# The last two experts' outputs stay on chip, with their work in another order

**Profile.** The page is one execution under the profiler, slowest core; times in us unless marked ns, Lnnn a source line. Parts: engine busy times, 40 slices in busy tenths (PEclk is TensorE's granted clock), DMA queues, the critical chain, the costliest instruction groups (busy, mean ns, idle before and its releaser), DMA issues.

```text
span 849.6 us, 11119 instructions
## 1 busy us (share of the span) xinstructions
PE 825.1 (97%) x3821; PEld 682.6 (80%) x3821; DVE 572.1 (67%) x651; ACT 450.5 (53%) x458; POOL 79.1 (9%) x74
## 2 busy tenths in 40 slices
PE   9999999999999999999999999979999999999984
PEld 8788788888888888888888888868888888888752
DVE  4887434434458984522454788978999889999547
ACT  4555434434566663423242434657888688886620
POOL 1000000100000000000000002621112111120140
PEclk9999999999999999999999999999999999999997
DMA  7242325553333333335324744799999999999552
GB/s 219 72 115 83 96 78 158 192 171 99 99 93 101 87 91 109 92 95 167 120 85 168 277 158 189 234 384 388 368 383 377 391 390 381 384 382 386 187 216 99
DMA packets 112338, 173.48 MB, mean 204 GB/s; under 512 B 7525, under 2 KB 90126, under 8 KB 100534
## 3 DMA queue, kind: packets, MB, share of 16 engines
q1 hardware_dynamic: 106342, 159.80, 53.3%
q0 software_dynamic: 5968, 13.32, 4.1%
HBM read 163.49 MB, written 16.82 MB: 212 GB/s over the span
## 4 chain that ended last, share of the span: by engine, by line
PE 87%; DVE 5%; DMA 2%; issue 2%; POOL 2%; ACT 1%; DVEq 0%; ACTq 0%; POOLq 0%
PE psA L650 7%; PE psA L651 7%; PE psA L652 7%; PE psB L651 6%; PE psB L650 6%; PE psB L652 6%; PE psA L839 5%; PE psA L837 5%; PE psA L838 5%; PE psB L862 3%; PE psB L863 3%; PE psB L864 3%; PE psD L650 2%; PE psD L652 2%; PE psD L651 2%
## 5 line engine op out<-in xcount | busy, mean ns | idle before, releaser
L1484 DVE TENSOR_TENSOR elo<-est,ehi 128x2048 fp32r<-128x2048 f32 x96 | 214.7, 2287 | 23.6 <-ACT ehi L1118 23.6
L1118 ACT ACTIVATE ehi<-est 128x2048 fp32r<-128x2048 f32 x96 | 178.1, 1914 | 16.5 <-DMA est<-in_w_exp_gate_dram 8.0
L1274 DVE TENSOR_TENSOR wlo<-wst,whi 128x1024 fp32r<-128x1024 f32 (+1 forms) x76 | 95.1, 1251 | 92.4 <-ACT whi L957 91.3
L957 ACT ACTIVATE whi<-wst 128x1024 fp32r<-128x1024 f32 (+1 forms) x76 | 81.9, 1078 | 72.3 <-PE psB L652 30.6
L837 PE MATMUL psA<-ehi,xe_hi 128*128 128x512 f32 x256 | 101.4, 396 | 0.6 <-DVE elo L1484 0.6
L839 PE MATMUL psA<-ehi,xe_lo 128*128 128x512 f32 x256 | 99.9, 390 | 0.0
L838 PE MATMUL psA<-elo,xe_hi 128*128 128x512 f32 x256 | 99.7, 389 | 0.0
L650 PE MATMUL psB<-xT_hi,whi 128*128 128x512 f32 x208 | 81.0, 390 | 0.0
L652 PE MATMUL psB<-xT_hi,wlo 128*128 128x512 f32 x208 | 80.9, 389 | 0.0
L651 PE MATMUL psB<-xT_lo,whi 128*128 128x512 f32 x208 | 80.9, 389 | 0.0
L837 PEld LDWEIGHTS psA<-ehi,xe_hi 128*128 128x128 f32 x256 | 48.3, 189 | 10.1 <-issue 0.7
(11 more groups left out here) (328 smaller groups left out, 1514.7 us busy)
## 6 DMA issues: line engine op xcount, KB each, us to landing
est<-in_w_exp_gate_dram SPq DMA_DIRECT2D x32, 1024.0 KB
est<-in_w_exp_up_dram SPq DMA_DIRECT2D x32, 1024.0 KB, 7.8
est<-in_w_exp_down_dram SPq DMA_DIRECT2D x32, 1024.0 KB, 9.1
wst<-in_w_in_dram SPq DMA_DIRECT2D x60, 512.0 KB, 3.9
wst<-in_w_branch_r_dram SPq DMA_DIRECT2D x8, 640.0 KB, 4.4
ys<-zero POOLq DMA_DIRECT2D x8, 512.0 KB, 2.9
wst<-in_w_branch_a_dram SPq DMA_DIRECT2D x8, 512.0 KB, 3.5
o_st<-in_w_out_dram SPq DMA_DIRECT2D x8, 512.0 KB, 4.5
```

The source lines that it names most:

```text
L957: A(whi[p][:, 0:K, :], wst[p][:, 0:K, :], ACT.Copy).then_inc(w_hi, 1)
L1118: A(ehi[s][:], est[s][:], ACT.Copy).then_inc(gu_hi if s < 4 else d_hi, 1)
L1274: V.tensor_tensor(wlo[p][:, 0:K, :], wst[p][:, 0:K, :], whi[p][:, 0:K, :], ALU.subtract).then_inc(w_lo, 1)
L1484: V.tensor_tensor(elo[s][:], est[s][:], ehi[s][:], ALU.subtract).then_inc(gu_lo if s < 4 else d_lo, 1)
```

**Starting point.**

- time, median of 3 runs: 852.89 us (852.64 to 853.67)
- the profiled execution: time, span: 851.28 us, 849.6 us
- TensorE busy over the span: 825.1 us (97%)
- stretch 800.15 to 809.60 us: PE busy, granted clock: 9.45 of 9.45 us, 1.00
- stretch 809.60 to 820.19 us: PE busy, granted clock: 8.34 of 10.59 us, 0.84
- stretch 829.00 to 849.60 us: PE busy, DVE busy: 8.60 and 16.82 of 20.60 us

**Computes.**

```python
def grouped_moe(x, w_router, b_router, w_gate, w_up, w_down):
    gates = shared_group_router(xt, w_router, b_router).astype(x.dtype)   # two of 16 per token
    for e in range(N_EXPERTS):
        h = jax.nn.silu(xt @ w_gate[e]) * (xt @ w_up[e])                  # (512,1024)@(1024,512), twice
        out = out + gates[:, e:e + 1] * (h @ w_down[e])                   # (512,512)@(512,1024)
...
moe = grouped_moe(x, ...)
x = layer_norm(DN_ALPHA * x + moe, ln2_g[l], ln2_b[l])
```

**Modification.** Expert 14's y is no longer scattered to device memory: like 15's it stays on chip in two parts (`prev_hi`, `prev_lo`), placed by a one-hot matrix `prev_by`. Expert 13 is now the last whose scatter the loads of `yg` wait for, and they are issued once the gate product of 15 is done, in buffers of their own for each tile; the norm's weights are loaded behind them. PE's order becomes: gate and up of 15, first half of 14's down product, transposes of 15, second half of 14's down, down of 15 (from weights and hidden parts in buffers of their own). POOL adds `x1` to one slot of a tile, DVE adds the other slot, and PE has one identity product and two one-hot products a tile. DVE's order of the last norm's work changes for the first tile. The branches for `more > 0` blocks, which this input does not enter, are cut here.

```diff
@@ -205,11 +205,18 @@
         last_hi = at("last_hi", 72, [P, D], F32R)
         last_lo = at("last_lo", 92, [P, D], F32R)
         last_by = at("last_by", 104, [P, S], F32R)
-        ln2_gb = at("ln2_gb", 162, [P, 2, D])
+        ln2_gb = at("ln2_gb", 0, [P, 2, D])
+        dl_hi = [at(f"dl_hi{n}", 16 + 8 * n, [P, 4, DF], F32R) for n in range(2)]
+        dl_lo = [at(f"dl_lo{n}", 32 + 8 * n, [P, 4, DF], F32R) for n in range(2)]
+        h15_hi = at("h15_hi", 158, [P, KF, P], F32R)
+        h15_lo = at("h15_lo", 160, [P, KF, P], F32R)
+        prev_hi = at("prev_hi", 162, [P, D], F32R)
+        prev_lo = at("prev_lo", 166, [P, D], F32R)
+        prev_by = [at(f"prev_by{t}", o, [P, P], F32R) for t, o in enumerate([202.5, 203.5, 204, 205.5])]
         chosen_by = at("chosen_by", 152, [P, 2, TT, P], BF16)
         first_by = at("first_by", 150, [P, TT, P])
 
-        yg = at("yg", 0, [P, 2, TT, D])
+        yg = [[at(f"yg{n}{t}", o + 4 * n, [P, D]) for t, o in enumerate([48, 56, 64, 96])] for n in range(2)]
 
         pairs = [ctx.enter_context(nc.psum_tensor(f"ps{n}", [P, 2, S], F32)) for n in "CDAB"]
         psC = pairs[0:2]
@@ -481,26 +491,34 @@
             for s in (4, 5):
                 load_expert(sp, NE - 1, s)
 
+            def load_pair(t, landed):
+                for n in range(2):
+                    sp.dma_start(yg[n][t][:], ys[n * S + t * P:n * S + (t + 1) * P, :]).then_inc(landed, 16)
+
+            sp.wait_ge(y_stored[0], (NE // 2 - 1) * 16)
+            sp.wait_ge(y_stored[1], (NE // 2 - 2) * 16)
+            sp.wait_ge(more_stored, 16)
+            sp.wait_ge(gu_used, 4 * NE - 2)
+            for t in range(TT):
+                load_pair(t, got[t])
             sp.wait_ge(plan_done, 2)
...
+            sp.wait_ge(gu_used, 4 * NE)
+            sp.wait_ge(more_stored, more * 16 + 16)
             for n, v in enumerate((ln2_g, ln2_b)):
                 sp.dma_start(ln2_gb[:, n, :], v.to_broadcast([P, D])).then_inc(ln2_landed, 16)
-
-            for p in range(2):
-                sp.wait_ge(y_stored[p], (NE // 2 - 1) * 16)
-            sp.wait_ge(gu_used, 4 * NE)
-            sp.wait_ge(more_stored, more * 16 + 16)
-            for t in range(TT):
-                for n in range(2):
-                    sp.dma_start(yg[:, n, t, :], ys[n * S + t * P:n * S + (t + 1) * P, :]).then_inc(got[t], 16)
             for t in range(TT):
                 sp.wait_ge(out_ready, t + 1)
-                sp.dma_start(out2[t * P:(t + 1) * P, :], yg[:, 0, t, :]).then_inc(stored, 16)
+                sp.dma_start(out2[t * P:(t + 1) * P, :], yg[0][t][:]).then_inc(stored, 16)
             sp.wait_ge(stored, 16 * TT)
 
 
@@ -556,7 +574,7 @@
                 pool.wait_ge(y_evac, b * 2 + 2)
                 pool.indirect_dma_start(out=ys, out_offset=bass.IndirectOffsetOnAxis(ap=idx, axis=0),
                                         in_=yb[b % 2][:], in_offset=None, bounds_check=ROWS - 1,
-                                        oob_is_err=False).then_inc(y_stored[b % 2] if b < NE - 2 else more_stored, 16)
+                                        oob_is_err=False).then_inc(y_stored[b % 2] if b < NE - 3 else more_stored, 16)
 
             pool.wait_ge(x1_stored, 16 * TT)
             for e in (1, 2):
@@ -576,8 +594,11 @@
                 gather(b, lists[:, b, 0:1].bitcast(U32))
                 if b >= 4:
                     scatter(b - 4, lists[:, b - 4, 1:2].bitcast(U32))
-            for b in range(NE - 4, NE - 1):
+            for b in range(NE - 4, NE - 2):
                 scatter(b, lists[:, b, 1:2].bitcast(U32))
+            for t in range(TT):
+                pool.wait_ge(got[t], 32)
+                nc.gpsimd.tensor_tensor(yg[0][t][:], yg[0][t][:], x1[:, t, :], ALU.add).then_inc(pre_done, 1)
             pool.wait_ge(plan_done, 2)
             more = pool.value_load(plan[0:1, 7:8], min_val=0, max_val=BLOCKS - NE)
             with pool.If(more > 0):
@@ -849,11 +867,11 @@
                                   hb[:].rearrange("p (c k) -> p k c", k=KF)[:, k, :], ident[:])
                 mm.then_inc(h_t, 1)
 
-            def down(b, first=False):
+            def down(b, first=False, parts=range(2)):
                 pe.wait_ge(h_l, b + 1)
                 if not first:
                     pe.wait_ge(y_evac, b * 2)
-                for s in range(2):
+                for s in parts:
                     pe.wait_ge(d_lo, b * 2 + (s + 1))
                     for q in range(2):
                         k = 2 * s + q
@@ -910,34 +928,53 @@
                 turn(2 * i, 1, xe_landed[1], i * 16 + 16)
                 turn(2 * i + 1, 0, xe_landed[0], i * 16 + 16)
             turn(NE - 2, 1, xe_landed[1], NE // 2 * 16)
-            gate_up(NE - 1, parts=range(2))
-            down(NE - 2)
-            gate_up(NE - 1, parts=range(2, 4))
+            def last_down():
+                pe.wait_ge(h_l, NE)
+                for s in range(2):
+                    pe.wait_ge(d_lo, NE * 2 - 1 + s)
+                    for q in range(2):
+                        k = 2 * s + q
+                        for n in range(2):
+                            at_k = 2 * q + n
+                            pe.matmul(psA[n], h15_hi[:, k, :], dl_hi[s][:, at_k, :], start=(k == 0), stop=False)
+                            pe.matmul(psA[n], h15_hi[:, k, :], dl_lo[s][:, at_k, :], start=False, stop=False)
+                            mm = pe.matmul(psA[n], h15_lo[:, k, :], dl_hi[s][:, at_k, :], start=False,
+                                           stop=(k == KF - 1))
+                    mm.then_inc(d_used, 1)
+
+            gate_up(NE - 1)
+            down(NE - 2, parts=range(1))
             hidden_t(NE - 1)
-            down(NE - 1)
+            down(NE - 2, parts=range(1, 2))
+            last_down()
             pe.wait_ge(plan_done, 2)
             more = pe.value_load(plan[0:1, 7:8], min_val=0, max_val=BLOCKS - NE)
             with pe.If(more > 0):
-                pe.wait_ge(last_l, 2)
+                pe.wait_ge(last_l, 4)
...
 
             for t in range(TT):
-                pe.wait_ge(pre_done, t + 1)
-                if t == TT - 1:
-                    pe.wait_ge(y_evac, (more + NE) * 2)
+                pe.wait_ge(pair_done, t + 1)
+                if t == 2:
+                    pe.wait_ge(y_evac, NE * 2)
+                    pe.wait_ge(last_l, 4)
+                for h in range(2):
+                    pe.matmul(pairs[t][:, h, :], ident[:], yg[0][t][:, h * S:(h + 1) * S], start=True, stop=False)
+                if t == 0:
+                    pe.wait_ge(last_listed, 2)
                     pe.wait_ge(last_l, 2)
                 for h in range(2):
-                    for n in range(2):
-                        pe.matmul(pairs[t][:, h, :], ident[:], yg[:, n, t, h * S:(h + 1) * S],
-                                  start=(n == 0), stop=False)
-                if t == 0:
-                    pe.wait_ge(last_listed, 1)
-                    pe.wait_ge(last_l, 2)
+                    for part in (prev_hi, prev_lo):
+                        pe.matmul(pairs[t][:, h, :], prev_by[t][:], part[:, h * S:(h + 1) * S], start=False, stop=False)
                 for h in range(2):
+                    if t == 0:
+                        pe.wait_ge(last_l, 3 + h)
                     for part in (last_hi, last_lo):
                         mm = pe.matmul(pairs[t][:, h, :], last_by[:, t * P:(t + 1) * P], part[:, h * S:(h + 1) * S],
                                        start=False, stop=(part is last_lo))
@@ -1234,18 +1271,24 @@
                 turn(b)
 
             silu(NE - 1)
+            act.wait_ge(gu_lo, 4 * NE)
+            for n in range(2):
+                act.wait_ge(e_landed[4 + n], NE * 16)
+                A(dl_hi[n][:], est[4 + n][:], ACT.Copy).then_inc(d_hi, 1)
+            act.wait_ge(h_t, NE)
+            act.wait_ge(y_stored[0], (NE // 2 - 1) * 16)
+            A(h15_hi[:], psC[1][:, 0, :].rearrange("p (k c) -> p k c", c=P), ACT.Copy).then_inc(h_h, 1)
             for s in range(2):
-                y_out(NE - 2, s)
-            e_round(NE - 1, 4)
-            e_round(NE - 1, 5)
-            hidden_round(NE - 1)
-            act.wait_ge(y_stored[1], (NE // 2 - 1) * 16)
+                act.wait_ge(d_used, (NE - 1) * 2)
+                A(prev_hi[:, s * DF:(s + 1) * DF], psB[s], ACT.Copy, scale=lists[:, NE - 2, 2:3].bitcast(F32)).then_inc(y_evac, 1)
+            act.wait_ge(more_stored, 16)
             for s in range(2):
                 act.wait_ge(d_used, NE * 2)
-                A(last_hi[:, s * DF:(s + 1) * DF], psB[s], ACT.Copy, scale=lists[:, NE - 1, 2:3].bitcast(F32)).then_inc(y_evac, 1)
+                A(last_hi[:, s * DF:(s + 1) * DF], psA[s], ACT.Copy, scale=lists[:, NE - 1, 2:3].bitcast(F32)).then_inc(y_evac, 1)
...
@@ -1758,23 +1801,45 @@
             with dve.Fori(2, NE - 1) as b:
                 turn(b)
             dve.wait_ge(lists_landed, 16)
-            token, tail = keys[:, 0, :], keys[:, 1, :]
```

(115 more changed lines are left out.)

**Forecast.** TensorE was taken to bound the kernel up to the last down product, VectorE the last norm after it. First scaling 8.1 us earlier, minus 1.75 us of moments, gave some 6.3 us off: 846.6 us, range 844.8 to 849.0.

**After the run.** Change in run time: +0.32%.

| | before | after |
|---|---|---|
| time, median (20 runs each) | 853.08 us (851.93 to 854.07) | 855.66 us (853.96 to 856.93) |
| ratio, 95% interval | | 1.0032 [1.0026, 1.0038] |
| the profiled execution: time, span | 851.28, 849.6 us | 855.56, 853.9 us |
| TensorE busy, VectorE busy | 825.1, 572.1 us | 822.3, 585.5 us |

The change makes the kernel slower by 0.32%. The two traces are not at the same time where the change begins: expert 14's hidden rows are formed at 785.36 us in the one of before and at 787.10 us in the one of after. Without it the spans differ by 853.9 - 849.6 - 1.74 = 2.6 us, as the medians do.

The account below looks back on a forecast made before the run.

Parts of the forecast that it names:

- The order of the last two experts: At TensorE's gap before 15's down product: half of 14's fills it; down product ends near 814.9 instead of 820.19 us.
- The start of the loads: Ahead of the last sums: loads of yg move from 810.02 to about 801 us, when 13's scatter lands.
- The sums as work beside work: GpSimd's last add ends near 817 us, VectorE's fourth pair sum, queued ahead of 15's remainder, near 818.3.
- The first sum behind the last pair sum: VectorE's fourth pair sum, not TensorE, sets the first tile's sum: about 820.2 instead of 824.5 us.
- The tail: Last norm: first scaling near 823.1 instead of 831.22 us, second tile's 1.75 us moments behind it, four tiles at 4.8 stay.
- The way to slower that was named: yg's 4 MB compete with 15's last down weights, landing some 15 instead of 4.9 us; kernel 854.5 us; slower 0.03.

**Why the prediction was wrong.**

The forecast was 846.6 us, 6.3 us faster; the kernel took 855.66 us against 853.08, slower by 0.32%. The main cause is where the change puts the pair sums, the four additions, one a tile, that join the two loaded slots: on VectorE, in its queue ahead of 15's remainder (`last_lo`, the low part of 15's output), which the first tile's sum needs, and beside GpSimd's adds of `x1`, which hold them up. TensorE stood idle for 6.95 us until the remainder came, and went on at a granted clock of 0.50. So the last norm's first scaling came only 0.6 us earlier than before, and behind it VectorE spent 1.75 us on moments that the change puts there and waited 1.43 us for TensorE: the 2.6 us of the loss. With only the remainder moved ahead of the sums of tiles 1 to 3 the kernel took 851.55 us, and with the sums put back on TensorE 851.34 us; each gives back over 4 us and ends 0.17% faster than the kernel before.

- **The order of the last two experts: right, with one size off.** The down products were to end 5.3 us earlier. With the trace of after shifted by the 1.74 us by which it is already late ahead of the change (called the clock of before here), they end near 816.0 instead of 820.19, 4.2 us earlier. A wait of 1.11 us is left: the second piece of 15's down weights landed 7.5 us after its issue, and ScalarE and VectorE split it ahead of the hidden rows.
- **The start of the loads: this step failed.** The prediction had them at 801 us, when expert 13's scatter lands. That is 4.1 us behind the scatter's issue at 796.88 in the trace of before, which doesn't show this landing; the one landing of a scatter that it shows there, 3.2 us, is expert 14's. The scatter of 13 took 8.79 us, with 15's down weights in flight beside it, and the loads were issued at 807.88, 806.1 on the clock of before: 5.1 us of the error. Nor was 8.79 us an exception: the four scatters ahead of it in the trace of after took 9.6 to 9.8 us each.
- **The sums as work beside work: this step failed too.** The prediction added GpSimd's adds and VectorE's sums as if each engine ran alone. In the trace of after a sum that starts at 819.00 while GpSimd adds takes 3.38 us, and one that runs alone 1.2. With 13's scatter sent to another tensor, so that the loads were issued at 799.58, as early as the prediction had wanted, VectorE's four one-hot operations, 0.88 us together where no add runs, took 8.25, three of them as long as an add of GpSimd, and the kernel took 853.25 us. So the early start gave back 2.4 us and did not make the forecast true. With the loads as the change has them and GpSimd's adds given to VectorE instead, every sum took 1.2 us and the kernel 853.09 us. The Trainium skill, "SBUF — State Buffer", section "SBUF: two separate sides", states that a VectorE operation with two inputs in SBUF, the on-chip memory (against a GpSimd operation that reads SBUF, as the adds do), or in a two-port mode, and one of GpSimd exclude each other from a shared port pair, for a whole instruction. The trace agrees where sum and add meet; and 14's remainder, which has one input in PSUM, took 1.40 us beside an add, as it does alone.
- **The first sum behind the last pair sum: seen, and priced too low.** The prediction did say that VectorE's fourth pair sum, ahead of 15's remainder, sets the first tile's sum, at 820.2 us. It came at 827.8 on the clock of before. The 7.6 us are, by the trace of after, 5.1 of the scatter, 0.2 of the loads, 0.5 of the last add (2.89 us instead of 2.36), 0.9 of the last pair sum, which had to wait for the one before it, and 0.9 of TensorE, whose granted clock was 0.50 after its idle stretch. The prediction did not ask whether the remainder had to stand there.
- **The tail: nearly right.** The second tile's moments behind the first scaling were in the sum with 1.75 us. To them came 1.43 us in which VectorE waited for the third tile's sum, which was late from the idle stretch and the granted clock of 0.50. With the remainder ahead of the sums this wait is gone.
- **The way to slower that was named: wrong in its mechanism.** Loads of `yg` that take the bandwidth from 15's last down weights were to cost. With the loads issued at 799.58 us that piece landed 7.08 us after its issue, no later than in the changed kernel, where the loads came behind it (7.5).

What stays open is why a scatter needs 8.8 us to land there. The DMA engines were busy for 0.79 of that time, and for 0.40 of the 3.2 us of 14's in the trace of before, and the instruction that issues it took GpSimd 1.97 us for 13's and 0.97 for 14's; no run separates these. Nor does a run show what the remainder ahead of the sums and an early start of the loads give together.

**What to carry to other kernels.**

When work moves from one engine's queue to another's, look at what now stands behind it: an operation that waits for late data must not stand ahead of one that is ready and that a third engine needs. Before VectorE and GpSimd are given sums over SBUF at the same time, look for operations that wait for the other engine's (3.38 us instead of 1.2 here), and price the pair by what they take together. A landing time holds for the transfer it was read from: here one scatter landed after 3.2 us and the one before it, beside a stream of weights, after 8.8.

**What the runs showed that was not expected.**

- VectorE and GpSimd take turns by whole operations, and short ones lose most: a one-hot operation of about 0.22 us (0.88 for four) took 2.4 us, the length of one add of GpSimd, three times in a row.
- An indirect scatter landed after 8.79 us beside weight loads, and 9.7 and 9.8 us in the two turns of the expert loop before it.
- After 6.9 us without a matmul TensorE's granted clock was 0.50 for the next 3.9 us (the 1.2 GHz level, with four products in 2.08 instead of 0.92 us), then 0.95.
